# When ScalarE rounds the convolved block inside the second attention: after the copies of the probabilities, or ahead of the GELU

## The chip, the cores and the metric

The kernel runs on one core of a Trainium2 chip. The metric is the device time of one execution in microseconds (us); lower is better. Five engines matter here: TensorE (PE in the rows), VectorE (DVE), ScalarE (ACT), GpSimd (POOL) and SyncE, which issues the DMAs. Each works through its own list of instructions in order, and they meet through semaphores.

## The reference

Two transformer-like blocks follow each other on an input of 512 tokens by 1024 channels. The change lies in the second block, between its projections and its recurrence. Cut to what matters there:

```python
proj = h @ w_in                                  # queries, keys, values, u, g, two gates
u    = centred_depthwise_conv(u, conv_w, conv_b) # 4 taps along the tokens, per channel
r, i = sigmoid(u @ wa + ba), sigmoid(u @ wx + bx)# block-diagonal gate products of the convolved u
h    = rg_lru(u, ...)                            # linear recurrence in both directions
g    = gelu(g)                                   # multiplies the recurrence
s    = q @ k.T + alibi, masked to +-128 tokens   # 16 heads, 4 key/value heads
p    = exp(s - m) / (sum(exp(s - m)) + exp(sink - m))
o    = p @ v
```

Every product is computed to almost float32 accuracy from three products of a rounded type (fp32r): each operand is split in a rounded part `hi` and the rest `lo`, and `hi*hi + hi*lo + lo*hi` is summed. So the convolved u, which the gate products of the recurrence read, must be rounded (`a_hi`) and its rest taken (`a_lo`) before the recurrence begins.

## The kernel before, in words

Activations are kept transposed, 128 channels by 512 tokens per block. A weight matrix comes in slabs of 128 x 1024 numbers, one DMA each. For every slab ScalarE makes the rounded half (`split(n)` in ScalarE's program, line 488), VectorE the rest (`split` in VectorE's program, line 933), and TensorE runs 24 matmuls over it (`gemm`, lines 1623 to 1625), 8 blocks times the three products. A ring of four slabs lies between them.

The second attention, `attention(att2, ...)`, has 16 units: 4 query blocks of 128 tokens times 4 groups of four heads. Its four first and four last units see two blocks of keys, the eight in the middle three ("chunks" below). Between the steps of the attention each engine works on one slab of the projections of u and g per unit: slab `u2` of channel block m at even units u = 2m, slab `g2` of the same block at odd units 2m+1. One unit u goes so:

- TensorE: the 24 matmuls of slab u+1 into bank 0 of the PSUM tensor `gp`; the transposes of the probabilities of unit u (line 1828); the scores of unit u+2 (`scores`, line 1807); then the outputs of unit u (line 1838), which wait until ScalarE has copied the transposed probabilities out of PSUM (`pt_ready`).
- ScalarE: it takes the outputs of unit u-1 out of PSUM (`take_outputs`, line 664), splits a slab, computes the exponentials of unit u+1 (`exponentials`, lines 651 and 654), calls `gate(u+1)`, and copies the transposed probabilities of unit u (`probs_t`, line 673). `gate` is `inputs2`: for an even number it copies the new u block out of PSUM to `tmp`, for an odd one it applies the GELU to the g block on its way out of PSUM (`take`, line 561). The function tables of the exponential and of the GELU are not loaded together, so an ACT_TABLE_LOAD stands ahead of each change of function; a plain copy needs none.
- VectorE: scores to logits, their maximum and its negative (`logits(u+2)`, lines 1204 to 1215); the inverse sums and the scaling of the probabilities of unit u+1 (lines 1220 to 1228); then `between(u+1)`, which is its own `inputs2`: the rest of a slab (line 933), and for an even number the four steps of the convolution of channel block m (lines 1440 to 1445, the last one raises `h_val`), for an odd one the rest `a_lo` of the convolved block (line 968).

So the convolution of block m stands in VectorE's list after the scaling of unit 2m, and its rounding `a_hi` stands in ScalarE's list in unit 2m. TensorE reads `a_hi` and `a_lo` of these blocks only after the attention, in `recurrence_gates`. There are eight such roundings, m = 0 to 7.

Of the kernel before, what the change touches and what calls it, by code (L numbers as in the profile page):

```python
# [22 lines left out]
ACT = mybir.ActivationFunctionType  # L23
# [50 lines left out]
SLAB, _n = {}, 0  # L74
# [55 lines left out]
def build(nc, slabs, params, s5p, s5bt, s5b, s5c, bias1, nd2, x_in, out):  # L130

    ctx = ExitStack()
    with ctx:
# [19 lines left out]
        def region(at, *shape):  # L153
            n = int(np.prod(shape))
            assert at + n <= AR, (at, shape)
            v = arena[:, at:at + n]
            if len(shape) == 2:
                v = v.rearrange("p (a b) -> p a b", a=shape[0])
            if len(shape) == 3:
                v = v.rearrange("p (a b c) -> p a b c", a=shape[0], b=shape[1])  # L160
            if len(shape) == 4:
                v = v.rearrange("p (a b c d) -> p a b c d", a=shape[0], b=shape[1], c=shape[2])
            return v
# [55 lines left out]
        G2 = region(20352, DC, T)  # L219
# [137 lines left out]
        def bank(name, k):  # L357
            tensor, i = PLACE[OUT[name] + k]
            return tensor[:, i, :]
# [9 lines left out]
        class Attention:  # L369
# [3 lines left out]
            def __init__(self, first, chunk0, pairs, back, forth, q, kt, k0, v0, vt, logit, pt, sinks, name):  # L373
                self.units = [(b, pp, hp) for b in range(T // P) for pp in range(pairs) for hp in range(2)]
                self.u0, self.q, self.kt, self.k0, self.v0, self.vt = first, q, kt, k0, v0, vt
                self.logit, self.pt, self.sinks, self.name, self.pairs = logit, pt, sinks, name, pairs
                self.units_of_logit = 1.0 if name else 8.0
                self.chunks, self.done = [], []
                g = chunk0
                for b, _, _ in self.units:  # L380
                    js = [(j, b - back + j) for j in range(back + forth + 1) if 0 <= b - back + j < T // P]
                    self.chunks.append([(g + n, j, kb) for n, (j, kb) in enumerate(js)])
                    g += len(js)
                    self.done.append(g)
# [21 lines left out]
        att2 = Attention(len(att1.units), att1.done[-1], 2, 1, 1, Q2, KV2, 0, 2, VT2, logit2, PT2, "sinks2", "")  # L406

        def by_heads(v):
            return v.rearrange("p (h q) -> p h q", h=2)
# [68 lines left out]
        def _(act):  # L478
            S = Tally(act, act_step)

            def split(n):

                if n >= NSLAB:
                    return
                act.wait_ge(s_raw[RAW_BUF[n]], 16 * RAW_USE[n])
                if n >= RING:
                    act.wait_ge(half_done, 2 * (n - RING + 1))
                nc.scalar.activation(w_hi[:, n % RING, :], raw(n), ACT.Copy).then_inc(w_hi_ready, 1)  # L488
# [69 lines left out]
            def take(name, m, dst, src=None, func=ACT.Copy, scale=1.0):  # L558

                act.wait_ge(half_done, 2 * (SLAB[name] + m + 1))  # L560
                nc.scalar.activation(dst, bank(name, m) if src is None else src, func, scale=scale).then_inc(out_read, 1)
# [43 lines left out]
            def z_chunk(ct):  # L605

                act.wait_ge(y_done, ct + 1)
                nc.scalar.activation(U[:, ct, :].rearrange("p (b s) -> p s b", s=STEP),
                                     mp[:, Y_BANK[ct], :].rearrange("p (s b) -> p s b", s=STEP), ACT.Gelu_apprx_tanh).then_inc(z_val, 1)
                act.wait_ge(z_val, ct + 1)  # L610
                nc.scalar.activation(h_hi[:, 4 + ct, :], U[:, ct, :], ACT.Copy).then_inc(h_hi_ready, 1)
# [24 lines left out]
                        z_chunk(SSM_OUT.index(n))  # L636
                    n += 1

            def attention(A, slab0, gate, values_late=False, high=None):

                def keep_values():
                    for pp in range(A.pairs):
                        act.wait_ge(vt_done, pp + 1 + (A.u0 > 0))
                        nc.scalar.activation(A.vt[:, pp, :, :].rearrange("p a b -> p (a b)"), mp[:, 3 + pp, :],
                                             ACT.Copy).then_inc(vt_ready, 1)

                def exponentials(u):
                    row = mini[u % 3]
                    lo, hi = A.span(u)
                    act.wait_ge(nb_ready, A.u0 + u + 1)  # L650
                    nc.scalar.activation(row[:, 3, :], row[:, 2, :], ACT.Exp)
                    for h in range(4):
                        L = A.logit[u % 2][:, h, lo:hi]
                        ins = nc.scalar.activation(L, L, ACT.Exp, bias=row[:, 1, h:h + 1], scale=1.0 / A.units_of_logit,  # L654
                                                   accum_out=row[:, 4, h:h + 1])
                    ins.then_inc(ex_done, 1)

                def take_outputs(u):
                    act.wait_ge(at_done, A.u0 + u + 1)
                    o = by_heads(mp[:, 5, 0:2 * P])  # L660
                    if A.name:
                        nc.scalar.activation(A.of_heads(h_hi, u), o, ACT.Copy).then_inc(h_hi_ready, 1)
                    else:
                        nc.scalar.activation(A.of_heads(A.q, u), o, ACT.Copy).then_inc(at_copied, 1)

                n = len(A.units)
                if not values_late:
                    keep_values()
                    split(slab0 + AHEAD)
                def probs_t(u):  # L670
                    for x, (g, j, _) in enumerate(A.chunks[u]):
                        act.wait_ge(pt_done, g + 1)
                        nc.scalar.activation(A.pt[:, j, :], mp[:, 3 + x, :], ACT.Copy).then_inc(pt_ready, 1)

                exponentials(0)
                if values_late:
                    keep_values()
                    split(slab0 + AHEAD)
                gate(0)
                for u in range(n):  # L680
                    if u:
                        take_outputs(u - 1)
                    if u + 1 < n:
                        split(slab0 + u + 1 + AHEAD)
                        exponentials(u + 1)
                        gate(u + 1)
                    probs_t(u)
                    if high and u % 2 == 0:
                        high(u // 2)
                take_outputs(n - 1)  # L690
                if A.name:
                    z_chunk(CT - 1)

            def gate_s(u):
                take("gate_s", u, gate2[u], func=ACT.Tanh, scale=0.5)

            attention(att1, SLAB["gate_s"], gate_s)


# [71 lines left out]
            def inputs2(u):  # L771

                m = u // 2
                if u % 2 == 0:
                    take("u2", u, tmp[m % 2])
                    return
                take("u2", u, G2[:, m, :], func=ACT.Gelu_apprx_tanh)

            def convolved_hi(m):
                act.wait_ge(h_val, V_AT["uc"] + m + 1)  # L780
                nc.scalar.activation(a_hi[:, m, :], UC[:, m, :], ACT.Copy).then_inc(a_hi_ready, 1)

            attention(att2, SLAB["u2"], inputs2, values_late=True, high=convolved_hi)


            act.wait_ge(decay_ready, 1)
# [1400 lines left out]
```

## Time and profile before

| | us |
|---|---|
| median of 3 runs | 1448.79 |
| lowest to highest | 1446.78 to 1449.63 |
| the profiled execution: its time | 1448.79 |
| the profiled execution: its span | 1446.8 |

In the profiled execution TensorE is busy for 98% of the span, VectorE for 62% and ScalarE for 43%. The granted clock of TensorE is 0.99 of full speed on the mean over the span. The second attention takes the stretch from about 770 to 925 us. An engine's idle time matters only where the work that ends the span waits behind it, and here that is nearly always TensorE's.

### The profile page before, as it was taken

How to read it: one execution, taken by the hardware profiler on the slowest of the kernel's cores; microseconds unless marked ns; L12 is line 12 of the kernel's file. 1: busy time of each engine (PE TensorE's matmuls, PEld its weight loads, DVE VectorE, ACT ScalarE, POOL GpSimd, SP SyncE). 2: the span in 40 equal slices, each digit the busy share in tenths (PEclk: the TensorE clock that was granted, in tenths of full speed). 3: DMA queues.
4: the chain of work that ended last, by engine and by line, in shares of the span. 5: the costliest groups of instructions: out<-in, count | busy, mean ns of one | idle time of the engine just before them, and what ended most of it. 6: DMA issues, size and time to landing. Idle time of an engine off the chain costs nothing.

```text
span 1446.8 us, 17500 instructions
## 1 busy us (share of the span) xinstructions
PE 1411.6 (98%) x7110; PEld 1141.7 (79%) x7110; DVE 893.8 (62%) x1316; ACT 619.7 (43%) x988; POOL 1.9 (0%) x7
## 2 busy tenths in 40 slices
PE   8999999999999999999999999999999999999997
PEld 6776777788788888887787777778888888888886
DVE  7988764747635355354667888579964443453446
ACT  6473553424312222132336777788553321331232
POOL 0000000000000000000000000000000000000000
PEclk9999999999999999999999999999999999999999
DMA  5222124231333333233131111323233333333233
GB/s 203 81 59 89 59 73 131 75 120 57 95 97 101 104 87 102 87 98 105 46 104 57 59 56 49 115 73 102 87 100 97 95 102 93 97 100 104 88 87 102
DMA packets 37983, 131.60 MB, mean 91 GB/s; under 512 B 4448, under 2 KB 6752, under 8 KB 37648
## 3 DMA queue, kind: packets, MB, share of 16 engines
q1 hardware_dynamic: 37008, 127.02, 28.9%
q0 software_dynamic: 352, 3.34, 0.6%
q8 instruction: 56, 0.92, 0.3%
q10 hardware_dynamic: 544, 0.13, 0.0%
q14 instruction: 23, 0.19, 0.0%
HBM read 128.39 MB, written 2.10 MB: 90 GB/s over the span
## 4 chain that ended last, share of the span: by engine, by line
PE 83%; DVE 8%; ACT 6%; issue 2%; DMA 1%; SPq 0%; DVEq 0%; ACTq 0%
PE gp L1623 23%; PE gp L1625 22%; PE gp L1624 22%; PE mp L1838 2%; PE mp L1807 2%; DVE w_lo L933 1%; ACT w_hi L488 1%; PE mp L1828 1%; PE mp L1719 1%; PE mp L1721 1%; PE mp L1720 1%; PE mp L1781 1%; PE mp L1623 1%; PE mp L1624 1%; PE mp L1625 1%
## 5 line engine op out<-in xcount | busy, mean ns | idle before, releaser
L1623 PE MATMUL gp<-h_hi,w_hi 128*128 128x512 f32 x944 | 371.0, 393 | 4.8 <-DVE w_lo L1010 1.9
L1624 PE MATMUL gp<-h_lo,w_hi 128*128 128x512 f32 x944 | 368.3, 390 | 0.0
L1625 PE MATMUL gp<-h_hi,w_lo 128*128 128x512 f32 x944 | 368.2, 390 | 0.0
L933 DVE TENSOR_TENSOR w_lo<-raw,w_hi 128x1024 fp32r<-128x1024 f32 x201 | 245.4, 1223 | 124.2 <-ACT w_hi L488 123.9
L488 ACT ACTIVATE w_hi<-raw 128x1024 fp32r<-128x1024 f32 x201 | 210.4, 1051 | 136.3 <-PE gp L1625 71.9
L1623 PE MATMUL gp<-a_hi,w_hi 128*128 128x512 f32 x652 | 256.1, 393 | 2.5 <-DVE w_lo L933 1.6
L1625 PE MATMUL gp<-a_hi,w_lo 128*128 128x512 f32 x652 | 253.9, 389 | 0.0
L1624 PE MATMUL gp<-a_lo,w_hi 128*128 128x512 f32 x652 | 253.8, 389 | 0.0
L1623 PEld LDWEIGHTS gp<-h_hi,w_hi 128*128 128x128 f32 x944 | 177.4, 188 | 49.8 <-issue 7.8
L1625 PEld LDWEIGHTS gp<-h_hi,w_lo 128*128 128x128 f32 x944 | 177.8, 188 | 37.4
L1624 PEld LDWEIGHTS gp<-h_lo,w_hi 128*128 128x128 f32 x944 | 177.6, 188 | 35.9
L1623 PEld LDWEIGHTS gp<-a_hi,w_hi 128*128 128x128 f32 x652 | 122.4, 188 | 32.2 <-issue 4.5
L1625 PEld LDWEIGHTS gp<-a_hi,w_lo 128*128 128x128 f32 x652 | 122.4, 188 | 25.7
L1624 PEld LDWEIGHTS gp<-a_lo,w_hi 128*128 128x128 f32 x652 | 122.5, 188 | 24.7
L742 ACT ACTIVATE h_hi<-arena 128x512 fp32r<-128x512 f32 x32 | 20.2, 633 | 134.4 <-DVE arena L1348 134.4
L1554 DVE TENSOR_TENSOR arena<-gp,R 128x512 f32<-128x512 f32 x44 | 30.5, 692 | 68.9 <-PE gp L1625 68.9
L899 ACT ACTIVATE a_hi<-arena 128x512 fp32r<-128x512 f32 x22 | 13.9, 633 | 99.5 <-DVE arena L1557 99.5
L1375 DVE TENSOR_TENSOR arena<-arena,gp 128x512 f32<-128x512 f32 x24 | 16.5, 688 | 63.9 <-PE gp L1625 63.9
L933 DVE TENSOR_TENSOR w_lo<-arena,w_hi 128x1024 fp32r<-128x1024 f32 x30 | 36.7, 1224 | 29.8 <-ACT w_hi L488 29.8
L654 ACT ACTIVATE arena<-arena 128x256 f32<-128x256 f32 (+2 forms) x96 | 49.9, 522 | 0.0
L896 ACT ACTIVATE arena<-arena 128x512 f32<-128x512 f32 x22 | 13.9, 632 | 82.2 <-DVE arena L1554 82.2
L1563 DVE TENSOR_TENSOR arena<-arena,gp 128x512 f32<-128x512 f32 x22 | 15.1, 687 | 53.9 <-PE gp L1625 53.9
(301 smaller groups left out, 1672.1 us busy)
## 6 DMA issues: line engine op xcount, KB each, us to landing
raw<-slabs SPq DMA_DIRECT2D x201, 512.0 KB, 3.6
arena<-slabs SPq DMA_DIRECT2D x30, 512.0 KB, 3.6
arena<-x_in POOLq DMA_DIRECT2D x1, 2048.0 KB, 8.3
out_t<-arena SPq DMA_DIRECT2D x8, 256.0 KB, 2.2
arena<-x_in SPq DMA_DIRECT2D x3, 512.0 KB, 6.5
arena<-bias POOLq DMA_DIRECT2D x1, 1024.0 KB, 5.1
arena<-x_in SPq DMA_DIRECT2D x2, 256.0 KB, 3.8
raw<-slabs SPq DMA_DIRECT2D x2, 256.0 KB, 4.1
```

The costliest lines, as they stand in the source:

```text
L488: nc.scalar.activation(w_hi[:, n % RING, :], raw(n), ACT.Copy).then_inc(w_hi_ready, 1)
L654: ins = nc.scalar.activation(L, L, ACT.Exp, bias=row[:, 1, h:h + 1], scale=1.0 / A.units_of_logit, accum_out=row[:, 4, h:h + 1])
L742: nc.scalar.activation(h_hi[:, k, :], fbuf[k % 2], ACT.Copy).then_inc(h_hi_ready, 1)
L933: TT(w_lo[:, n % RING, :], raw(n), w_hi[:, n % RING, :].bitcast(F32), ALU.subtract).then_inc(w_lo_ready, 1)
L1375: TT(Fo[:, m, :], Fo[:, m, :], src, ALU.add).then_inc(out_read, 1)
L1554: TT(tmp[e], take("ff2", s0 + 2 * c + e), R[:, :], ALU.mult).then_inc(out_read, 1)
L1563: TT(X[:, m, :], X[:, m, :], src, ALU.add).then_inc(out_read, 1)
L1623: pe.matmul(dst, hi, x_hi(t), start=t == 0, stop=False)
L1624: pe.matmul(dst, hi, x_lo(t), start=False, stop=False)
L1625: ins = pe.matmul(dst, lo, x_hi(t), start=False, stop=t == tiles - 1)
L1807: pe.matmul(A.scores(i)[:, lo:hi], A.q[rows, 4 * pp + h4, b * P:(b + 1) * P], A.kt[rows, A.k0 + pp, k_lo:k_hi], start=True, stop=True).the ...
L1838: ins = pe.matmul(mp[HD * p:HD * p + HD, 5, 0:2 * P], A.vt[:, pp, kb, HD * p:HD * p + HD], A.pt[:, j, 2 * P * p:2 * P * (p + 1)], start=x ...
```

## The change

The rounding of the convolved block moves within ScalarE's list. Before, it was a function of its own, called at the end of every even unit, after the copies of the transposed probabilities. Now it stands in `inputs2` for odd numbers, ahead of the GELU, and so ahead of the copies of the probabilities as well. The wait for the convolution (`h_val`) moves with it. The number of instructions does not change.

```diff
-            def attention(A, slab0, gate, values_late=False, high=None):
+            def attention(A, slab0, gate, values_late=False):
 ...
                         exponentials(u + 1)
                         gate(u + 1)
                     probs_t(u)
-                    if high and u % 2 == 0:
-                        high(u // 2)
                 take_outputs(n - 1)
 ...
                 if u % 2 == 0:
                     take("u2", u, tmp[m % 2])
                     return
-                take("u2", u, G2[:, m, :], func=ACT.Gelu_apprx_tanh)
-
-            def convolved_hi(m):
                 act.wait_ge(h_val, V_AT["uc"] + m + 1)
                 nc.scalar.activation(a_hi[:, m, :], UC[:, m, :], ACT.Copy).then_inc(a_hi_ready, 1)
-
-            attention(att2, SLAB["u2"], inputs2, values_late=True, high=convolved_hi)
+                take("u2", u, G2[:, m, :], func=ACT.Gelu_apprx_tanh)
+            attention(att2, SLAB["u2"], inputs2, values_late=True)
```

ScalarE's list in unit 4, the first even unit with three chunks, before. `h_value` is the semaphore of the convolution, `half_slab_done` that of the slab's matmuls, `probs_transposed` that of the transposes, `attention_done` that of the outputs:

```order
L651 ACTIVATE arena<-arena 128x4 [waits maximum_ready]
L654 ACTIVATE arena<-arena 128x384 x4
L561 ACT_TABLE_LOAD
L561 ACTIVATE arena<-gp 128x512 [waits half_slab_done]
L673 ACTIVATE arena<-mp 128x512 [waits probs_transposed] x3
L781 ACTIVATE a_hi<-arena 128x512 [waits h_value]
L664 ACTIVATE arena<-mp 128x2x128 [waits attention_done]
```

And the same place in the changed kernel, where line 776 is the rounding that was line 781:

```order
L651 ACTIVATE arena<-arena 128x4 [waits maximum_ready]
L654 ACTIVATE arena<-arena 128x384 x4
L776 ACTIVATE a_hi<-arena 128x512 [waits h_value]
L561 ACT_TABLE_LOAD
L561 ACTIVATE arena<-gp 128x512 [waits half_slab_done]
L673 ACTIVATE arena<-mp 128x512 [waits probs_transposed] x3
L664 ACTIVATE arena<-mp 128x2x128 [waits attention_done]
```

The rounding with its wait has moved ahead of three things: the table load of the GELU, the GELU, and the copies of the probabilities. The lists of the other engines are the same as before.

## Rows read from the trace of the kernel before

**Rows 1.** The page: its first line and TensorE's busy time.
```profile
span 1446.8 us, 17500 instructions
PE 1411.6 (98%) x7110; PEld 1141.7 (79%) x7110; DVE 893.8 (62%) x1316; ACT 619.7 (43%) x988; POOL 1.9 (0%) x7
```

**Rows 2.** Waits of TensorE, 770 to 945 us: us in total, times, longest.
```profile
PE mp L1838 <- ACT arena L673: 2.6, 4, 0.9
```

**Rows 3.** Timeline of TensorE around unit 6: start, us, instruction, idle time before it.
```profile
828.90 1.52 PE L1838 MATMUL mp<-arena 128*64 128x256 f32 x12
...
838.91 1.52 PE L1838 MATMUL mp<-arena 128*64 128x256 f32 x12
```

**Rows 4.** Timeline of ScalarE in unit 6.
```profile
832.79 0.21 ACT L651 ACTIVATE arena<-arena 128x4 f32<-128x4 f32 x1 [1.00 <-DVE arena L1215]
...
835.41 1.28 ACT L561 ACT_TABLE_LOAD   x1
836.70 0.60 ACT L561 ACTIVATE arena<-gp 128x512 f32<-128x512 f32 x1
837.20 1.57 ACT L673 ACTIVATE arena<-mp 128x512 f32<-128x512 f32 x3
838.63 0.65 ACT L781 ACTIVATE a_hi<-arena 128x512 fp32r<-128x512 f32 x1
840.46 0.38 ACT L664 ACTIVATE arena<-mp 128x256 f32<-128x256 f32 x1 [1.18 <-PE mp L1838]
```

**Rows 5.** Timeline of VectorE in unit 6.
```profile
828.42 1.49 DVE L1204 SCALAR_TENSOR_TENSOR arena<-arena,mp 128x384 f32<-128x384 f32 x3 [2.23 <-PE mp L1807]
...
837.69 0.75 DVE L1445 SCALAR_TENSOR_TENSOR arena<-arena,par 128x511 f32<-128x511 f32 x1
```

**Rows 6.** Timeline of all three engines in unit 2, which has two chunks.
```profile
790.58 1.08 DVE L1204 SCALAR_TENSOR_TENSOR arena<-arena,mp 128x256 f32<-128x256 f32 x3 [2.14 <-PE mp L1807]
...
798.51 0.75 DVE L1445 SCALAR_TENSOR_TENSOR arena<-arena,par 128x511 f32<-128x511 f32 x1
...
799.29 0.63 ACT L781 ACTIVATE a_hi<-arena 128x512 fp32r<-128x512 f32 x1
...
799.89 1.08 PE L1838 MATMUL mp<-arena 128*64 128x256 f32 x8
```

**Rows 7.** Timeline of VectorE, ScalarE and TensorE in unit 14, the last even one.
```profile
913.26 1.08 ACT L673 ACTIVATE arena<-mp 128x512 f32<-128x512 f32 x2
...
913.64 0.75 DVE L1445 SCALAR_TENSOR_TENSOR arena<-arena,par 128x511 f32<-128x511 f32 x1
...
914.48 1.08 PE L1838 MATMUL mp<-arena 128*64 128x256 f32 x8 [0.88 <-ACT arena L673]
```

**Rows 8.** Timeline of VectorE and ScalarE in unit 0.
```profile
776.67 0.75 DVE L1445 SCALAR_TENSOR_TENSOR arena<-arena,par 128x511 f32<-128x511 f32 x1
...
780.39 0.60 ACT L561 ACTIVATE arena<-gp 128x512 f32<-128x512 f32 x1 [1.60 <-PE gp L1625]
```

**Rows 9.** Timeline of TensorE where it resumes after two idle times.
```profile
113.17 3.21 PE L1781 MATMUL mp<-arena 32*32 32x512 f32 x32 [2.65 <-DVE arena L1125]
...
383.73 0.50 PE L1643 MATMUL mp<-h_hi,w_hi 128*128 128x512 f32 x1 [2.06 <-DVE h_lo L977]
```

**Rows 10.** Busy time of each engine by window; the number after POOL is the granted clock.
```profile
114.00:118.00 4.00, 4.00 (x64) 2.48 (x60) 3.93 (x6) 1.47 (x2) 0.00 (x0) 0.57 0.29 115
...
384.00:388.00 4.00, 4.00 (x12) 3.10 (x12) 1.68 (x2) 1.74 (x2) 0.00 (x0) 0.57 0.34 110
```

**Rows 11.** Chain that ended last: start, us, what; one pair of steps, twice.
```profile
113.17 3.21 PE mp L1781 x32
116.37 2.64 PE mp L1787 x64
...
126.69 2.29 PE mp L1781 x32
128.98 1.87 PE mp L1787 x64
```

## The prediction

> **What bounds the kernel now.** I read the page first: TensorE is busy for 1411.6 of 1446.8 us [rows 1], so the other engines cost time only where they make TensorE wait. I then asked for TensorE's waits in the second attention and just behind it, where the change lies. For copies of the probabilities it waited there 2.6 us in four places, at most 0.9 us in one [rows 2]. So the present place of the rounding costs almost nothing, and the question is what the new place costs. For that I read one even unit with three chunks, unit 6, on each engine.
>
> TensorE ends its scores and starts the outputs of unit 6 at 838.91 with no idle time of note [rows 3]. ScalarE gets the maximum at 832.79, computes the exponentials, is done with them when the table load starts at 835.41, applies the GELU at 836.70 and copies the probabilities from 837.20 to 837.20 + 1.57 = 838.77 [rows 4]; TensorE's outputs follow 0.14 us later. VectorE starts on the logits of unit 7 at 828.42, when TensorE's scores come, and from there works without a pause until the convolution of block 3 ends at 837.69 + 0.75 = 838.44 [rows 5]. The point of the whole forecast is these last two numbers: the exponentials are over at 835.4, the convolution only at 838.4. ScalarE now uses those 3 us for the table load, the GELU and the copies, and takes the rounding when its input has just come, at 838.63.
>
> **The change part by part.** It adds and removes no instruction. It moves one ScalarE instruction of 0.65 us, eight times, with its wait.
>
> *What leaves the old place.* The rounding no longer stands between the copies and the taking of the outputs. That gives nothing: in unit 6 ScalarE sat idle 1.18 us for TensorE behind it [rows 4], and the 0.65 us only make that idle time longer. VectorE's rest `a_lo` is taken much later in its list, and TensorE reads both only after the attention.
>
> *What comes at the new place.* ScalarE's list is in order, so the table load, the GELU and the copies stand behind the wait for the convolution, and TensorE's outputs and its whole list stand behind the copies. Nothing hides that: VectorE's chain from the logits to the end of the convolution is started by TensorE's scores of unit 2m+1, so it moves along with TensorE and cannot catch up. Its length is 838.44 - 828.42 = 10.02 us with three chunks [rows 5]. Behind its end comes on ScalarE:
>
> - release to start 0.03 us (798.51 + 0.75 = 799.26 to 799.29 [rows 6]), rounding 0.65, step to the next instruction 0.02,
> - table load 1.28 and step 0.01, GELU until the copies start 0.50, three copies 1.57, release of TensorE 0.14 [rows 3, 4].
>
> That is 4.2 us (4.20 with three copies; with two copies of 1.08 us, as in unit 14 [rows 7], 3.7). So from the start of the logits to the outputs of the even unit there will be 10.02 + 4.20 = 14.22 us where there are now 838.91 - 828.42 = 10.49 [rows 3, 5]: **3.7 us more per unit**. Units 4, 8 and 10 repeat unit 6 to 0.01 us. Four times 3.7 is 14.9.
>
> In unit 2 (two chunks) the chain is 799.26 - 790.58 = 8.68, the outputs now stand at 9.31 [rows 6]; 8.68 + 3.71 - 9.31 gives 3.1 us more. Unit 12 repeats it: 6.2 for both. In unit 14 the convolution ends at 914.39 and the outputs start at 914.48 [rows 7]: 914.39 + 3.71 - 914.48 = 3.6 us more. In unit 0 the convolution is over at 777.42, while the GELU waits for its slab until 780.39 [rows 8]; rounding and table load, 1.95 us, fit into the 2.97 between, and it costs nothing. **The sum of the waits is 14.9 + 6.2 + 3.6 = 24.7 us.** I know of nothing that gives it back: the odd units behind each start from TensorE's outputs and slab again, and what follows the attention waits for TensorE's list.
>
> *A rule on the table load.* The row gives 1.28 us from the load's start to the GELU [rows 4]. The Trainium skill (ScalarE: Activation LUTs, What ACT_TABLE_LOAD costs) says that a switch of the set costs a drain of about 1.38 us as well. By it the seven places would cost 9.7 us more; the trace disagrees, since the GELU starts 0.01 us after the load's end, and the sum goes by the row.
>
> *The clock.* The trace of before has no idle time of 3 us in this attention, so what such a gap does to TensorE is bounded by the nearest rows. After idle times of 2.65 and 2.06 us [rows 9] the granted clock over the 4 us just behind was 0.57 [rows 10], which is mostly the lower of its two levels, 1.2 instead of 2.4 GHz. What one such stretch costs when it falls wholly on work is seen where the same pair of steps runs twice: 3.21 + 2.64 against 2.29 + 1.87, so 1.69 us [rows 11]. The new gaps are longer, 3.1 to 4.5 us (unit 14 has 0.88 of its own already). The bounds for one gap are 0 and 1.69 if there is one such stretch; less than 0 is excluded, since a lower clock cannot speed work. Longer idle time makes a fall likelier, but part of the slow stretch can pass while TensorE still waits. I take 1.3 us, near the upper row. Behind the outputs come 24 matmuls, transposes and the next scores, all on the path, so it counts in full: 7 x 1.3 = **9.1 us**.
>
> The Trainium skill's rule (TensorE: Matmul & The Clock Gate, Why this matters for your kernels) is that idle gaps between bursts of matmuls put the clock back to half. The two places in the trace agree with it. Taken at its word, all seven gaps would fall, and without it the sum would stop at 24.7.
>
> *The sum.* The profiled execution took 1448.79 us, its span 1446.8 and 2.0 around it, and its time is also the median of the three runs. 1448.8 + 24.7 + 9.1 = **1482.6 us**.
>
> **The rivals.**
>
> *The waits without the clock.* If TensorE's clock stays up, or falls only while it waits, the time is 1448.8 + 24.7 = 1473.5. For it: transposes and scores run close ahead of each gap, and the two falls in the trace stood elsewhere. Against it: falls came after gaps of hardly more than 2 us.
>
> *Longer slow stretches.* The gap has transposes and small products on both sides, so that the clock may stay low for two such stretches after one another, the first partly in the gap. With 2.4 us a gap (one and a half of the 1.69) the time is 1448.8 + 24.7 + 16.8 = 1490.3. For it speaks the length of the gaps, against it that both falls in the trace ended after one.
>
> *The convolution is there in time.* If VectorE came to the convolution 3 us earlier relative to ScalarE, only the rounding itself would be added, in the units where the copies already set the outputs (4, 6, 8, 10 and 14): 5 x 0.67 = 3.4, 1452.2. It would need VectorE's chain to have a pause before it in before's trace that shrinks. There is none between 828.42 and 838.44, and its start is TensorE's.
>
> *Faster.* The rounding's old place is free: the outputs are taken, the next slab is split and the next exponentials begin 0.65 us earlier. If that stood on the path in all eight units, it would give 8 x 0.65 = 5.2 and 1443.6. It decides if the outputs are ready less than 0.65 us after the copies. The 1.18 us of idle time ahead of line 664 speak against it [rows 4], and the new wait stands before.
>
> **How the numbers follow.** Waits and clock together 0.72, waits alone 0.17, longer slow stretches 0.06, the convolution in time 0.03, faster 0.02. The forecast is the first, 1482.6, whose own range is 1477 to 1487. The range goes from 1469, below the case without the clock, to 1490. Faster by over 0.2% (2.9 us, about what a measurement of this kernel can tell from no change) has 0.02; within 0.2% has 0.02, part of the convolution-in-time case; slower has the rest, 0.96.
>
> **What the new profile would show.** ScalarE's rounding should sit idle about 3.0 us for VectorE's line 1445 in units 4, 6, 8 and 10, and about as long in 2, 12 and 14. TensorE's line 1838 should wait for line 673 seven times by 3 to 4.5 us, some 27 us in all instead of 2.6. The table load should start after the rounding. In unit 0 nothing should change. The granted clock should be about 0.5 for a few us at each of the seven places; if it is 1.00 throughout, the first rival holds. The forecast fails if ScalarE's rounding starts straight behind the exponentials, or if the distance from the logits' start to the outputs stays near 10.5 us.

## The result, and the profile after

| | before, same session | after |
|---|---|---|
| median, us | 1447.78 | 1482.38 |
| lowest to highest | 1446.75 to 1449.63 | 1479.48 to 1484.34 |
| the profiled execution: its time | 1448.79 | 1484.7 |
| the profiled execution: its span | 1446.8 | 1482.7 |

The changed kernel is slower: 34.6 us between the medians, ratio 1.0235 with a 95% interval of 1.0215 to 1.0257. The forecast was 1482.6.

The page of the changed kernel, its first line, TensorE's busy time and granted clock by slice, and the group of instructions that the new wait is charged to (busy us, mean ns, then the idle time just before it):

```profile
span 1482.7 us, 17500 instructions
PE 1425.2 (96%) x7110; PEld 1150.3 (78%) x7110; DVE 893.6 (60%) x1316; ACT 620.1 (42%) x988; POOL 1.9 (0%) x7
...
PEclk9999999999999999999999989899999999999999
...
L1833 PE MATMUL mp<-arena 128*64 128x256 f32 x216 | 35.2, 460 | 28.8 <-ACT arena L673 28.8
```

As many instructions as before and nearly the same work on VectorE and ScalarE [rows 1]. TensorE's busy time has grown by 13.6 us with no instruction more: that part is the clock. The rest of the 35.9 us of span is idle time.

Lines have moved in the changed kernel: 1833 are the outputs (before 1838), 776 the rounding (781), 1802 the scores (1807), 1440 the last step of the convolution (1445), 1199 the logits (1204), 1618 to 1620 the slab's matmuls. TensorE's waits from 765 to 960 us (total, times, longest), which answer to the 2.6 of [rows 2], and ScalarE's from 770 to 960:

```profile
PE mp L1833 <- ACT arena L673: 27.1, 8, 4.5
...
ACT a_hi L776 <- DVE arena L1440: 22.0, 7, 3.2
```

ScalarE's timeline in unit 6, which answers to [rows 4]:

```profile
843.89 0.19 ACT L654 ACTIVATION_READ_ACCUMULATOR arena<-arena 128x1 f32 x1
847.15 0.63 ACT L776 ACTIVATE a_hi<-arena 128x512 fp32r<-128x512 f32 x1 [3.07 <-DVE arena L1440]
847.80 1.28 ACT L561 ACT_TABLE_LOAD   x1
849.10 0.60 ACT L561 ACTIVATE arena<-gp 128x512 f32<-128x512 f32 x1
849.59 1.57 ACT L673 ACTIVATE arena<-mp 128x512 f32<-128x512 f32 x3
854.17 0.39 ACT L664 ACTIVATE arena<-mp 128x256 f32<-128x256 f32 x1 [3.01 <-PE mp L1833]
```

The exponentials are over at 844.08. ScalarE then stands for 3.07 us with the table load, the GELU and the copies behind it, until the convolution ends at 846.37 + 0.75 = 847.12 (the row is in the next group). Those three would not have waited so long for inputs of their own: the table load needs none, TensorE ends the GELU's slab at 844.38 + 0.39 = 844.77, and the transposes end at 844.61 + 1.47 = 846.08. From the convolution's end to TensorE's outputs it takes 4.19 us. Where [rows 4] had a table load straight behind the exponentials, it now comes 3.7 us after them.

VectorE's logits of unit 7 and the last step of the convolution in unit 6, TensorE's transposes of unit 6, and its outputs of units 6 and 8:

```profile
837.11 1.48 DVE L1199 SCALAR_TENSOR_TENSOR arena<-arena,mp 128x384 f32<-128x384 f32 x3 [7.52 <-PE mp L1802]
...
846.37 0.75 DVE L1440 SCALAR_TENSOR_TENSOR arena<-arena,par 128x511 f32<-128x511 f32 x1
...
844.61 1.47 PE L1823 MATMUL mp<-par,arena 128*128 128x128 f32 x12
...
851.31 2.83 PE L1833 MATMUL mp<-arena 128*64 128x256 f32 x12 [3.74 <-ACT arena L673]
876.37 2.83 PE L1833 MATMUL mp<-arena 128*64 128x256 f32 x12 [3.75 <-ACT arena L673]
```

The outputs had no idle time before them and took 1.52 us [rows 3]. Now they wait 3.74 us, and then the same twelve matmuls take 2.83: TensorE resumes at the lower clock. Windows of the changed kernel, behind and around those two gaps (us, busy time of the engines, granted clock after POOL):

```profile
853.00:855.00 2.00, 2.00 (x10) 1.08 (x7) 1.83 (x3) 0.83 (x2) 0.00 (x0) 0.67 0.00 0
...
878.00:880.00 2.00, 2.00 (x8) 1.04 (x5) 1.90 (x3) 0.76 (x2) 0.00 (x0) 0.50 0.00 0
880.00:882.00 2.00, 2.00 (x7) 1.53 (x7) 0.00 (x0) 1.97 (x4) 0.00 (x0) 0.59 0.84 223
...
850.50:857.00 6.50, 5.69 (x24) 3.88 (x25) 4.16 (x12) 3.46 (x7) 0.00 (x0) 0.74 0.25 71
874.00:884.00 10.00, 7.63 (x28) 5.40 (x29) 5.69 (x13) 6.95 (x16) 0.00 (x0) 0.66 0.19 52
```

The clock is at its lower level, 1.2 GHz, again and again behind these gaps. Behind unit 6 it is back up within the window that ends at 855; behind unit 8 it stays down until almost 882. A mean of 0.74 over 6.5 us is 0.26 x 6.5 / 0.5 = 3.4 us at half clock, and 0.66 over 10 us is 6.8. In this execution four of the seven slow stretches lasted some 3.4 us (units 4, 6, 10, 12) and three about twice that (units 2, 8, 14).

To set waits and clock apart I take one stretch, from the start of unit 0's outputs to the start of unit 15's, the last. The windows of before, of the changed kernel, and of a second set of runs of the changed kernel on another chip (e8 below), in this order:

```profile
782.22:922.93 140.71, 138.03 (x770) 103.12 (x769) 115.60 (x253) 102.13 (x229) 0.00 (x0) 1.00 0.19 57
...
779.68:958.89 179.21, 152.09 (x770) 110.95 (x769) 115.58 (x253) 102.44 (x228) 0.00 (x0) 0.90 0.15 45
...
782.21:956.74 174.53, 147.39 (x770) 108.43 (x769) 115.60 (x253) 102.44 (x228) 0.00 (x0) 0.93 0.15 46
```

TensorE issues 770 matmuls in each. The stretch has grown by 38.5 us, of which 27.1 - 2.6 = 24.5 are waits for the copies and 14.0 the clock. In the second execution it grew by 33.8 with the same waits, so there the clock took 9.3. (The first of these two is the slowest of its session, 1484.7, the second the fastest of its own, 1482.54.) The span of the first grew by 35.9, less than its attention, because this execution came to unit 0 2.5 us earlier (779.68 against 782.22) than before's, with two slow stretches of the clock ahead of it where before's has four. Between the medians the 34.6 us leave 34.6 - 24.5 = 10.1 for the clock, as far as the rest of the program is alike on the median.

### The profile page after: what moved, and what is told of

Read it like the earlier page. It is cut to its first block, busy times and chain, and to the rows that moved or that the text cites. A ratio compares the mean times of both kernels' runs of the same rounds, so it can differ in the third digit from the quotient of the medians.

```text
span 1482.7 us, 17500 instructions
## 1 busy us (share of the span) xinstructions
PE 1425.2 (96%) x7110; PEld 1150.3 (78%) x7110; DVE 893.6 (60%) x1316; ACT 620.1 (42%) x988; POOL 1.9 (0%) x7
## 4 chain that ended last, share of the span: by engine, by line
PE 80%; DVE 11%; ACT 7%; issue 2%; DMA 0%; ACTq 0%; DVEq 0%
PE gp L1618 22%; PE gp L1619 22%; PE gp L1620 22%; DVE w_lo L928 2%; PE mp L1833 2%; ACT w_hi L488 1%; PE mp L1802 1%; PE mp L1823 1%; PE mp L1714 1%; PE mp L1716 1%; PE mp L1715 1%; DVE arena L1199 1%; ACT arena L673 1%; ACT L561 1%; PE mp L1618 1%
## 5 line engine op out<-in xcount | busy, mean ns | idle before, releaser
L1618 PE MATMUL gp<-h_hi,w_hi 128*128 128x512 f32 x944 | 374.8, 397 | 5.2 <-DVE w_lo L1005 2.4
L1833 PE MATMUL mp<-arena 128*64 128x256 f32 x216 | 35.2, 460 | 28.8 <-ACT arena L673 28.8
L1370 DVE TENSOR_TENSOR arena<-arena,gp 128x512 f32<-128x512 f32 x24 | 16.5, 687 | 63.4 <-PE gp L1620 63.4
L1199 DVE SCALAR_TENSOR_TENSOR arena<-arena,mp 128x256 f32<-128x256 f32 (+1 forms) x48 | 20.5, 482 | 52.9 <-PE mp L1802 52.9
L1833 PEld LDWEIGHTS mp<-arena 128*64 128x64 f32 x216 | 16.7, 157 | 43.6 <-issue 39.1
```

The costliest lines, as they stand in the source:

```text
L1199: STT(out=L[:, slot, lo:hi], in0=nd8[:, lo:hi], scalar=8.0 * 2.0 ** (-8.0 * (head + 1) / 16), in1=sc, op0=ALU.mult, op1=ALU.add).then_inc( ...
L1370: TT(Fo[:, m, :], Fo[:, m, :], src, ALU.add).then_inc(out_read, 1)
L1618: pe.matmul(dst, hi, x_hi(t), start=t == 0, stop=False)
L1833: ins = pe.matmul(mp[HD * p:HD * p + HD, 5, 0:2 * P], A.vt[:, pp, kb, HD * p:HD * p + HD], A.pt[:, j, 2 * P * p:2 * P * (p + 1)], start=x ...
```

## The experiments

My theory: ScalarE's wait for the convolution holds back the copies, TensorE idles seven times, and behind such a gap its clock is low. The rivals: what costs is the rounding itself in the path, or a drain of the table load, or the clock has nothing to do with the gaps. The first four experiments ran together with before, median 1447.2.

**e1: the same place, but an input that is long there.** The rounding stays ahead of the GELU and takes the block before.

```diff
-                act.wait_ge(h_val, V_AT["uc"] + m + 1)
-                nc.scalar.activation(a_hi[:, m, :], UC[:, m, :], ACT.Copy)...
+                if m:
+                    rounded(m - 1)      # the same wait and rounding, of block m - 1
                 take("u2", u, G2[:, m, :], func=ACT.Gelu_apprx_tanh)
```

The last block is rounded after the copies of unit 14, and VectorE takes the rest `a_lo` one block later too.

> The rounding keeps its new place ahead of the GELU, but takes the channel block before, whose convolution ended a unit pair ago, so nothing is waited for; the last block is rounded after the copies of unit 14. Theory (the wait for the convolution makes the loss): only the 0.65 us instruction itself is late, in units 4, 6, 8, 10 and 14, so 5 x 0.66 = 3.3 us over before, 1451, and no fall of the clock in the attention. Rival (the place ahead of the table load costs, whatever is waited for): seven gaps stay, 1475 to 1483.

Measured: 1450.13 us, ratio 1.0019 (1.0009 to 1.0028), +2.9. TensorE's waits in the attention, the outputs of unit 6, and the stretch:

```profile
PE mp L1842 <- ACT arena L673: 5.1, 6, 1.1
...
836.10 1.52 PE L1842 MATMUL mp<-arena 128*64 128x256 f32 x12 [0.56 <-ACT arena L673]
...
778.35:921.42 143.07, 138.02 (x771) 103.13 (x769) 115.59 (x253) 102.15 (x229) 0.00 (x0) 1.00 0.19 56
```

The place alone makes TensorE wait 0.56 us in unit 6, and the clock stays at 1.00. So (34.6 - 2.9) / 34.6, nine tenths of the loss, hang on the wait. The stretch grew by 2.36, less than the 3.3 that I had worked out with 0.66 for each of five roundings. In units 4, 6, 8 and 10 the wait grew by some 0.54, since the rounding's 0.63 overlaps the next instruction by 0.09, and in unit 14 it grew by only 0.27 (1.15 against 0.88).

**e2: GELU, then rounding, then copies.** The table load and the GELU pass while ScalarE would wait.

```diff
+                take("u2", u, G2[:, m, :], func=ACT.Gelu_apprx_tanh)
                 act.wait_ge(h_val, V_AT["uc"] + m + 1)
                 nc.scalar.activation(a_hi[:, m, :], UC[:, m, :], ACT.Copy).then_inc(a_hi_ready, 1)
-                take("u2", u, G2[:, m, :], func=ACT.Gelu_apprx_tanh)
```

> Of the changed kernel, the rounding with its wait stands after the GELU and ahead of the copies. The table load and the GELU then pass during the wait. Theory: from the convolution's end to the outputs 0.03 + 0.54 + 1.57 + 0.14 = 2.28 us instead of 4.20 (three chunks), so 1.8 us over before in units 4, 6, 8, 10, 1.2 in 2 and 12, 1.7 in 14: 11.3 us of waits, 1459 if the clock holds in these shorter gaps, up to 1471 if it falls at all seven for 1.7 us each. Rival (the table load's place does not matter, since it is off the path): 1482 as the changed kernel.

Measured: 1459.91 us, ratio 1.0087 (1.0072 to 1.0102), +12.7. Waits, the outputs of unit 6 and of unit 14, and the stretch:

```profile
PE mp L1833 <- ACT arena L673: 14.0, 9, 2.6
...
841.16 1.52 PE L1833 MATMUL mp<-arena 128*64 128x256 f32 x12 [1.82 <-ACT arena L673]
...
923.15 1.46 PE L1833 MATMUL mp<-arena 128*64 128x256 f32 x8 [2.57 <-ACT arena L673]
...
779.69:933.22 153.53, 139.81 (x769) 104.21 (x769) 115.29 (x252) 102.44 (x228) 0.00 (x0) 0.99 0.18 52
```

The stretch grew by 12.8, the waits by 11.4, of which 0.24 come in unit 0, ahead of the stretch. Behind gaps of 1.1 to 2.25 us (units 4 and 10 have 2.25) the outputs run at full speed; only behind the longest, 2.57 us, is there a slow stretch (1.46 for eight matmuls that took 1.08 before [rows 7]). It costs 1.6 us: from unit 14's outputs to unit 15's it takes 933.22 - 923.15 = 10.07 us, before 922.93 - 914.48 = 8.45.

**e3: the gaps of the changed kernel, filled.** Twelve products of 512 columns that nothing reads go into the second bank of `gp`, ahead of the scores, in the even units from 2 on. TensorE is kept busy, and the outputs still come as late.

```diff
+                    if not A.name and u and u % 2 == 0:
+                        pe.wait_ge(lane_read, 4 * (A.u0 + u + 2))
+                        for _ in range(12):
+                            pe.matmul(gp[:, 1, :], w_hi[:, ...], h_hi[:, 0, :], start=True, stop=True)
                     if u + 2 < n:
                         scores(u + 2)
```

> The changed kernel with 12 products of 512 columns (0.23 us each, results unused) ahead of the scores in the seven even units that have a gap. They fill some 2.7 us of each gap and delay nothing that is waited for. Theory (25 us are waits, the other 10 come from TensorE's lower clock behind the gaps): granted clock 1.00 throughout the attention, waits smaller in the list but the outputs of the even units no earlier after the logits (14.2 us), 1472 to 1474. Rival (the clock costs nothing on the path, the other 10 us come from elsewhere): 1482.

Measured: 1472.88 us, ratio 1.0175 (1.0148 to 1.0201), +25.7. Waits, the outputs of unit 6, the window behind them, and the stretch:

```profile
PE mp L1837 <- ACT arena L673: 7.8, 8, 1.7
...
848.72 1.52 PE L1837 MATMUL mp<-arena 128*64 128x256 f32 x12 [0.97 <-ACT arena L673]
...
849.00:853.00 4.00, 4.00 (x24) 2.98 (x21) 3.79 (x11) 2.70 (x4) 0.00 (x0) 1.00 0.01 4
...
781.51:948.50 166.99, 159.15 (x854) 119.45 (x853) 115.96 (x253) 102.47 (x228) 0.00 (x0) 0.99 0.16 48
```

This is the cleanest split. With 84 matmuls more than the changed kernel, the attention is 12.2 us shorter than in its first profiled execution and 7.5 shorter than in its second. The kernel's median is 9.5 us lower; with each median set against before in its own session it is 34.6 - 25.7 = 8.9, and 38.9 - 25.7 = 13.2 against e8. The outputs of unit 6 take 1.52 us again instead of 2.83. One slow stretch is left, behind unit 14, where I had expected a clock of 1.00 throughout; it costs 10.07 - 8.45 = 1.6 us again (the outputs of unit 14 start at 938.43). What remains of the 26.3 us in the stretch is the chain itself: 24.7. So the clock's part exists, the idle time brings it, and without it the change costs what the sum of the waits said.

**e4: two of the convolution's four steps left out.** This kernel computes another result, since two of the four taps are missing; the chain on VectorE is shorter by their time.

```diff
-                V.run(STT(out=y[:, 2:T], in0=x[:, 0:T - 2], ...))
-                V.run(STT(out=y[:, 1:T], in0=x[:, 0:T - 1], ...))
```

> The changed kernel with two of the four steps of the convolution left out, so another result. VectorE's chain is 2 x 0.785 = 1.57 us shorter. Theory (TensorE's outputs hang on the end of the convolution): each of the seven gaps shrinks by 1.57, 11.0 us in all, so 1471.4 or less, down to 1462 where the shorter gaps no longer bring the clock down. Rival (ScalarE's own list sets the gap, not VectorE's chain): 1482 as the changed kernel.

Measured: 1467.43 us, ratio 1.0138 (1.0123 to 1.0153), +20.2. Waits, the outputs of units 4 and 6, and the stretch:

```profile
PE mp L1829 <- ACT arena L673: 16.1, 8, 2.9
...
821.37 1.51 PE L1829 MATMUL mp<-arena 128*64 128x256 f32 x12 [2.59 <-ACT arena L673]
...
843.45 2.67 PE L1829 MATMUL mp<-arena 128*64 128x256 f32 x12 [2.17 <-ACT arena L673]
...
780.96:941.68 160.72, 144.61 (x771) 107.01 (x769) 105.42 (x239) 102.46 (x228) 0.00 (x0) 0.96 0.17 50
```

Shorter work on VectorE alone makes the loss smaller, with the lists of TensorE and ScalarE as they are in the changed kernel: the chain through VectorE sets it. The two rows of outputs are worth a look: after 2.59 us the matmuls run at full speed, after 2.17 us mostly at half. The length of a gap makes a fall likelier, it doesn't decide it alone. The four slow stretches cost 6.5 us here, the 20.0 by which the stretch grew less the 13.5 of the waits.

**e5: the table load ahead of the wait.** A GELU of one unused column stands before the wait, so that its table is loaded while ScalarE would wait.

```diff
+                S.run(nc.scalar.activation(col("pad", 1), col("eps"), ACT.Gelu_apprx_tanh))
                 act.wait_ge(h_val, V_AT["uc"] + m + 1)
```

> The changed kernel with a GELU of one number per partition, result unused, ahead of the rounding's wait, so that the table load passes during the wait; the GELU itself stays behind the rounding. Theory (the table load stands in the chain with its 1.28 us and nothing more): from the convolution's end to the outputs 2.9 us instead of 4.2, waits of 2.4 us in units 4, 6, 8, 10, 1.8 in 2 and 12, 2.3 in 14, 15.7 in all where the changed kernel has 24.7; with gaps of 1.7 to 3.2 us the clock should fall at some of them, as it did at four of seven with the two taps: 1463 to 1474, centre 1468. Rival (a table switch costs a drain as well, which stays): at least 9 us more than that. Rival (the table load is not on the path): 1482.

Measured: 1469.39 us, before 1448.04, ratio 1.0151 (1.0136 to 1.0167), +21.4. ScalarE and TensorE in unit 6, then the waits and the stretch:

```profile
839.01 1.28 ACT L775 ACT_TABLE_LOAD   x1
...
842.13 0.63 ACT L777 ACTIVATE a_hi<-arena 128x512 fp32r<-128x512 f32 x1 [1.62 <-DVE arena L1441]
842.67 0.58 ACT L561 ACTIVATE arena<-gp 128x512 f32<-128x512 f32 x1
...
844.85 2.83 PE L1834 MATMUL mp<-arena 128*64 128x256 f32 x12 [2.36 <-ACT arena L673]
...
PE mp L1834 <- ACT arena L673: 17.5, 8, 3.1
...
781.78:943.63 161.85, 144.34 (x770) 106.14 (x769) 115.56 (x253) 102.95 (x235) 0.00 (x0) 0.96 0.16 49
```

The gap of unit 6 shrinks from 3.74 to 2.36 us: by 1.38, the load's 1.28 and the 0.09 that rounding and GELU now overlap. No drain goes with the load.

**e6: before, with its other gaps filled.** Before's own trace has two falls outside the attention, behind idle times of TensorE [rows 9, 10]. Unused products were put ahead of `outputs(0)` of the first recurrence, ahead of the last part of the late tiles, and at the very start.

```diff
-WARM = 10
+WARM = 17
+                        if e == 0 and some[0]:
+                            for _ in range(8):
+                                pe.matmul(mp[:, 4, :], w_hi[:, n % RING, 0:P], h_hi[:, 0, :], ...)
+                    if n == SSM_OUT[0]:
+                        for _ in range(10):
+                            pe.matmul(mp[:, 5, :], w_hi[:, n % RING, 0:P], h_hi[:, 0, :], ...)
```

> The kernel before, and not the changed one, with unused products put where TensorE idles over 2 us elsewhere and the clock fell in the traces: 17 instead of 10 at the start, 10 ahead of the first recurrence outputs of the first block (before's idle time of 2.65 us), 8 in the first MLP ahead of the last chunk of two slabs (2.06 us). Theory (each such fall costs 1.6 to 1.7 us of the path, and before has one to four of them by execution): 3 to 5 us faster, 1443, and a narrower spread. Rival (the falls cost nothing, or the products delay the work behind them): 1447 to 1450.

Measured: 1448.93 us, before 1448.04, ratio 1.0008 (0.9999 to 1.0016). That missed. TensorE where it should have been covered:

```profile
383.16 0.50 PE L1646 MATMUL mp<-h_hi,w_hi 128*128 128x512 f32 x1 [2.05 <-DVE h_lo L977]
...
388.74 1.98 PE L1641 MATMUL mp<-h_hi,w_hi 128*128 128x512 f32 x8
```

The 2.05 us of idle time are still there and the eight products stand 5.6 us behind it, where nothing idled, at 1.8 us of their own.

**e7: before, with two gaps filled at their right places.** The eight products now stand ahead of tile 7 of the late tiles, the ten as in e6, and the start is as it was.

```diff
                         for t in some:
+                            if e == 0 and t == 6:
+                                for _ in range(8):
+                                    pe.matmul(mp[:, 4, :], w_hi[:, n % RING, 0:P], h_hi[:, 0, :], ...)
                             ready(t)
```

> As e6, with two of its three places and one put right: e6's trace shows its 8 products of the MLP ahead of the second slab's last chunk, where nothing idled, so that they cost 1.8 us; here they stand ahead of the seventh chunk of the first slab, where the 2.05 us of idle time are. The 10 products ahead of the first recurrence outputs stay, the start is as in before. Theory (a fall behind an idle time of 2 us and more costs 1.6 us of the path where it comes, which it did at both places in before's profiled execution): 1.5 to 3.3 us faster, 1445 to 1446.5. Rival (such falls come in only some executions, or the clock then falls elsewhere instead): no change that 5 rounds can tell.

Measured: 1445.75 us in 11 runs (1444.90 to 1446.21), before 1446.20 in 15 runs (1444.50 to 1450.27), ratio 0.999 (0.9982 to 0.9999). The same place, and a window behind it:

```profile
383.18 0.50 PE L1646 MATMUL mp<-h_hi,w_hi 128*128 128x512 f32 x1 [0.24 <-DVE h_lo L977]
...
384.00:388.00 4.00, 4.00 (x19) 3.30 (x18) 1.23 (x1) 1.19 (x2) 0.00 (x0) 1.00 0.37 117
```

The gap is covered and the clock is at 1.00 where before's profiled execution had 0.57 [rows 10]. The median moves by 0.5 us, less than the 1.5 to 3.3 expected. The reason is that these falls come only in some executions. The program up to the second attention is the same in before, the changed kernel and e1 to e4, and e1's profiled execution has the two idle times of [rows 9], 2.63 and 2.06 us, with no fall behind either:

```profile
113.56 2.36 PE L1785 MATMUL mp<-arena 32*32 32x512 f32 x32 [2.63 <-DVE arena L1126]
...
114.00:118.00 4.00, 4.00 (x97) 2.71 (x90) 3.93 (x5) 1.97 (x5) 0.00 (x0) 1.00 0.40 125
384.00:388.00 4.00, 4.00 (x19) 3.32 (x18) 0.67 (x1) 1.06 (x1) 0.00 (x0) 1.00 0.46 131
```

The 32 matmuls take 2.36 us where they took 3.21. Ahead of the attention e1 has one slow stretch, the changed kernel two, e2 three and before four, and unit 0's outputs start at 778.35, 779.68, 779.69 and 782.22. The runs of e7 lie within 1.3 us, those of before beside it within 5.8. That the filled gaps did this is not shown: e6 fills the first of them too and its runs lie within 5.0. This is the lowest median of the study and, within 0.2%, no change.

**e8: the changed kernel once more, on the chip of e7.**

> The changed kernel once more, on the chip and beside the runs of before that the others share, to set the filler and the shortened chains against it: 1479 to 1485, and a granted clock that falls at all seven gaps of the attention in its profile, with one or two slow stretches of 3.4 us each.

Measured: 1485.12 us (1482.54 to 1486.65), before 1446.2, ratio 1.0266 (1.0246 to 1.0287), +38.9, just above the 1479 to 1485 expected. Its waits are the same 27.1 us. In this execution, the outputs of units 6 and 8, and the window behind each:

```profile
852.53 2.83 PE L1833 MATMUL mp<-arena 128*64 128x256 f32 x12 [3.74 <-ACT arena L673]
877.48 1.52 PE L1833 MATMUL mp<-arena 128*64 128x256 f32 x12 [3.74 <-ACT arena L673]
...
852.00:856.00 4.00, 3.47 (x15) 2.00 (x16) 3.83 (x11) 0.99 (x3) 0.00 (x0) 0.59 0.00 0
877.00:881.00 4.00, 3.52 (x21) 2.62 (x22) 3.86 (x11) 2.29 (x4) 0.00 (x0) 1.00 0.00 0
```

Same gap, same work behind it: once 2.83 us at 0.59, once 1.52 at 1.00. Units 8 and 12 had no fall here, where I had expected one at all seven gaps; two of the other five had a double one.

The runs side by side. The waits are those of the rows above less before's 2.6, the stretch is the window less before's 140.71, and the rest is their difference, the part of the clock (e2 without the 0.24 ahead of its stretch):

| kernel | longest gap | waits more | stretch more | rest |
|---|---|---|---|---|
| e1 | 1.1 | 2.5 | 2.4 | -0.1 |
| e2 | 2.6 | 11.2 | 12.8 | 1.6 |
| e4 | 2.9 | 13.5 | 20.0 | 6.5 |
| e5 | 3.1 | 14.9 | 21.1 | 6.2 |
| after (e8) | 4.5 | 24.5 | 33.8 | 9.3 |
| after (first) | 4.5 | 24.5 | 38.5 | 14.0 |
| e3, gaps filled | 1.7 | 7.8 - 2.6 = 5.2, the rest filled | 26.3 | 1.6, one slow stretch |

Over the attentions of e2, e4, e5 and the two profiles of the changed kernel, a slow stretch followed none of the 8 gaps of 1.0 to 1.9 us, 8 of the 12 of 2.1 to 2.9, and 13 of the 15 of 3.0 to 4.5.

## Why the prediction was right, and where its steps missed

- **The bound.** TensorE's 2.6 us for the copies and 24.5 more after: held.
- **The new place.** Predicted 14.22 us from the start of unit 7's logits to unit 6's outputs. They started at 837.11 and the outputs at 851.31: 14.20. The rounding's wait was to be about 3.0 and was 3.07; TensorE's waits were to be some 27 us and were 27.1, in unit 14 the longest, 4.5. The table load came behind the rounding, and unit 0 did not change. Sum of the waits 24.7: measured 24.5 and, by e3, 24.7. The 0.2 lies in units 2 and 12, where TensorE waits 2.99 us each and not 3.1.
- **The old place gives nothing.** Held: ScalarE now idles 3.01 us for TensorE ahead of line 664, where it idled 1.18.
- **No drain behind the table load.** Held: the GELU starts 0.02 us after the load's end, and e5 gained no more than the load and an overlap. By the rule of the Trainium skill (ScalarE: Activation LUTs, What ACT_TABLE_LOAD costs), a drain beside each load, the change would have cost 9.7 us more; no trace here shows a drain.
- **The clock, per gap: this step was mis-sized.** I took 1.3 us with at most one slow stretch behind each of seven gaps. The first profiled execution has 14.0 / 7 = 2.0 us a gap, outside the bound of 1.69 that I had set, because three of the stretches were double. The second has 9.3 / 7 = 1.3, but made up otherwise: two gaps without a fall and two double stretches. The medians give 10.1 / 7 = 1.4 on the first chip and (38.9 - 24.5) / 7 = 2.1 on the second. So "all seven fall, once each" was wrong as a picture. The rival of longer slow stretches, at 0.06, was partly what happened, and it got too little of the chance. Whether the transposes and small products on both sides of the gap, which I named for it, make a stretch double, no run shows; why one gap brings a fall of 3.4 us, another one of 6.8 and a third none stays open. The term also rested on two falls of one execution, and e1 has the same two gaps without a fall; before's profile had a third slow stretch behind only 1.31 us of idle time (0.58 over 688 to 692 us) that the prediction does not use. So the forecast's closeness to 1482.38 is in part luck: the mean per gap came out near 1.3 on the first chip, made up of other parts, and on the second it was 2.1.
- **The rule on idle gaps.** The Trainium skill's rule that idle gaps between bursts of matmuls put the clock back to half (TensorE: Matmul & The Clock Gate, Why this matters for your kernels) pointed the right way. The traces agree with it in part: falls behind seven and five of the seven gaps of the changed kernel, falls behind 2.17 and 2.36 us, and none behind one of 3.74.
- **The rounding itself.** 0.66 us a unit in my expectation of e1, some 0.54 in four units of its trace and 0.27 in unit 14.

## What to carry to other kernels

Before an instruction with a wait is moved ahead in the list of an in-order engine, put two times of the trace beside one another: when its input is ready, and when the engine would get there. The difference is paid by everything queued behind, here 3.07 us of wait and the 0.65 of the moved instruction in unit 6, and 3.0 to 3.7 us in each of seven units; if the wait can't be avoided, put what doesn't need it (a table load, a GELU) in front. Then price TensorE's new idle time twice, once as time and once as a clock that may come back low; a few products that nothing reads, in the gap, gave some 9 us of it back (13 against e8).

## What the runs showed of the hardware that I had not expected

- Every slow stretch of TensorE's clock in these attentions lasted some 3.4 us, or about twice that. One cost 1.6 us (e2 and e3: one each, behind unit 14).
- The same gap of 3.74 us in the same execution is followed by twelve matmuls in 2.83 us or in 1.52 (e8). A single profile of such a kernel therefore sizes this term by chance: 14.0 and 9.3 us for one kernel.
- Before's own gaps bring a fall in one execution and none in another: idle times of 2.65 and 2.06 us were followed by a clock of 0.57 in before's profile, 2.63 and 2.06 us in the same part of the program by 1.00 in e1's. Filling two of them left the median where it was.
